# Two early weight pieces and a transpose moved ahead of the last product at each stage boundary, the second piece's low part on GpSimd behind a mixer

## The chip, the cores and the metric

The kernel runs on one core of one Trainium2 chip. The metric is the device time of one execution in microseconds (us). TensorE (PE) multiplies, VectorE (DVE), ScalarE (ACT) and GpSimd (POOL) do elementwise work, and SyncE (SP) issues the transfers from memory.

## The reference, cut to what matters

256 tokens of 1024 numbers pass through two blocks, each of two layers, each layer of three sub-stages: a gated feed-forward network, a mixer, and a second feed-forward network. Every sub-stage normalises its input, modulates it with numbers made from a condition vector `c`, and adds its gated result to `x`:

```python
def pre(h, j):
    return rmsnorm(h, norm_g[l, j]) * (1.0 + mod[:, j, 1]) + mod[:, j, 0]

x = x + 0.5 * (1.0 + mod[:, 0, 2]) * swiglu(pre(x, 0), ffn_wi[l, 0], ffn_wo[l, 0])
h = pre(x, 1)
...
x = x + (1.0 + mod[:, 1, 2]) * y
x = x + 0.5 * (1.0 + mod[:, 2, 2]) * swiglu(pre(x, 2), ffn_wi[l, 1], ffn_wo[l, 1])
```

`swiglu` is `(silu(gate) * up) @ wo` with a hidden width of 2816. The mixers are a gated linear recurrence, a differential attention, and (twice) a sparse attention beside a gated MLP. All is float32.

## The kernel before, in words

**Stages.** `PHASES` is twelve stages `(l, j)`: for each of the four layers a feed-forward stage (j = 0), a mixer (j = 1) and a feed-forward stage (j = 2). Between them lie eleven boundaries: four from a feed-forward stage into a mixer, four from a mixer into a feed-forward stage, and three from one feed-forward stage into the next.

**Weights.** A weight matrix comes in pieces of 128 x 2048 floats (1 MB). SP loads a piece in two halves into one of three slots of `raw` (`load`). ACT copies it, rounded, to `wH` (`cut`, L519), and DVE subtracts to get the low part `wL` (`cut`, L913), which frees the slot of `raw`. PE multiplies three times for each product (high by high, L1637; low by high, L1639; high by low, L1641). Pieces go through SP, ACT and DVE in one order. The very last piece of a feed-forward stage goes to buffers of its own, `lastH` and `lastL`.

**A feed-forward stage** has 11 chunks of 256 hidden units. In a turn PE multiplies by the first up piece, transposes the hidden values of the chunk before (`turn_hidden`, L1681), multiplies by the second up piece and then by the down piece, 72 products of 512 columns in all. In most turns of most stages DVE also makes four columns of later modulation from two further 1 MB transfers (`ada_products`, L926).

**A boundary.** `x` is held as two tiles of 128 tokens. The last four products of a stage end in the four banks of `PY`, two for each tile. DVE adds each bank into `x` (`output`, L985 and L986). For each tile ACT squares (`squares`, L541), DVE and ACT make `rstd` (`root`), and DVE multiplies an identity matrix with it (`scaled_identity`, L1011). PE then forms `x @ diag` in `turn_x` (L1648): eight float32 matmuls that transpose and scale at once, into `PY`. DVE (L1031) and ACT (L571) modulate the result, ACT rounds it to `xH` (L566) and DVE subtracts to `xL` (L1037). PE needs `xH`, `xL` and the two first pieces of the new stage to begin (`norm_and_first`); `turn_x(1)` stands behind the sixth of the eight products of tile 0. The first piece is cut at the end of the old stage, the second and the third within the boundary.

**What sets the order.** Every engine runs its program in order. Nothing is reordered at run time; each engine's function is written out by hand in its block (`sync`, `scalar`, `vector`, `tensor`), and semaphores join them. `s_split` counts finished low parts, `s_eaten` pieces that PE is done with, `s_xn` the scaled identities, `s_xt` half tiles transposed, `s_xl` finished quarters of `xL`.

**Memory.** `M` is an arena of 13312 words that the mixers use; in a feed-forward stage only its first 2048 words (`modf`) and `diag` behind them are in use, apart from the start.

## Time and profile before

| what | value |
|---|---|
| median of 3 runs | 2278.4 us (2277.99 to 2280.7) |
| the profiled execution's own time | 2280.97 us |
| its span | 2279.2 us |
| PE busy | 2169.8 us (95%) |
| PE weight loads busy | 1794.1 us (79%) |
| DVE busy | 1624.3 us (71%) |
| ACT busy | 1063.9 us (47%) |
| POOL busy | 0.2 us (0%) |
| granted TensorE clock, mean | 0.99 |
| transfers | 537.20 MB, mean 236 GB/s |
| chain that ended last | PE 86%, DVE 8%, ACT 4%, DMA 1%, issue 1% |

The span is the time from the first to the last recorded instruction; the own time is 1.8 us longer, and 2.6 us above the median of the three runs. Busy shares are averages over twelve stages.

### The profile page before, as it was taken

Reading aid. Unit: us, or ns where it says so; the run is one execution under the profiler, and the core shown is the slowest. Engines: PE = TensorE matmul, PEld = TensorE weight load, DVE = VectorE, ACT = ScalarE, POOL = GpSimd, SP = SyncE. Lnnn points to the kernel's source line nnn. Section 1 sums busy time; section 2 is a strip of 40 time slices with the busy share of each in tenths; the row PEclk is TensorE's granted clock in tenths of the full one; section 3 lists DMA queues with packets and bytes.
Section 4 is the critical chain, followed back from the end, with each engine's and each line's share of the span. In section 5 each row is a group of like instructions: output and inputs, shape, how many; then the busy total and the mean of one; then the engine's idle time right before and its main releaser. Section 6 shows DMA issues by size and latency. Waiting matters only on the chain.

```text
span 2279.2 us, 29533 instructions
## 1 busy us (share of the span) xinstructions
PE 2169.8 (95%) x10592; PEld 1794.1 (79%) x10592; DVE 1624.3 (71%) x2258; ACT 1063.9 (47%) x1267; POOL 0.2 (0%) x4
## 2 busy tenths in 40 slices
PE   3999989999999996999999999999999999999998
PEld 2888987788788874788788887778878888777887
DVE  6777767777787785677677766577767776657545
ACT  3344533534534465533543447653354344765334
POOL 0000000000000000000000000000000000000000
PEclk9999999999999997999999999999999999999999
DMA  7898524688688652398678863359857886344553
GB/s 310 317 336 321 211 88 147 237 310 316 225 327 318 240 183 76 132 339 303 213 282 307 313 224 130 131 185 341 302 212 281 308 311 225 132 131 147 194 192 130
DMA packets 128228, 537.20 MB, mean 236 GB/s; under 512 B 15024, under 2 KB 15760, under 8 KB 109200
## 3 DMA queue, kind: packets, MB, share of 16 engines
q1 hardware_dynamic: 128144, 536.06, 65.5%
q8 instruction: 55, 0.90, 0.2%
q14 instruction: 29, 0.24, 0.0%
HBM read 534.90 MB, written 1.10 MB: 235 GB/s over the span
## 4 chain that ended last, share of the span: by engine, by line
PE 86%; DVE 8%; ACT 4%; DMA 1%; issue 1%; SPq 0%; DVEq 0%; ACTq 0%
PE GU L1637 14%; PE GU L1641 14%; PE GU L1639 14%; PE PY L1637 11%; PE PY L1641 11%; PE PY L1639 11%; DVE wL L913 3%; PE TM L1681 1%; ACT wH L519 1%; PE PY L1945 1%; ACT M L571 1%; ACT xH L566 1%; DMA M<-in_ada_t 1%; PE PY L1648 1%; PE TM L1836 1%
## 5 line engine op out<-in xcount | busy, mean ns | idle before, releaser
L913 DVE TENSOR_TENSOR wL<-raw,wH 128x2048 fp32r<-128x2048 f32 x344 | 776.5, 2278 | 227.5 <-ACT wH L519 226.0
L519 ACT ACTIVATE wH<-raw 128x2048 fp32r<-128x2048 f32 x344 | 645.4, 1900 | 142.5 <-PE PY L1641 77.6
L1637 PE MATMUL GU<-wH,xH 128*128 128x512 f32 (+1 forms) x1584 | 627.6, 396 | 34.2 <-DVE xL L1037 30.8
L1641 PE MATMUL GU<-wH,xL 128*128 128x512 f32 (+1 forms) x1584 | 615.8, 389 | 0.0
L1639 PE MATMUL GU<-wL,xH 128*128 128x512 f32 (+1 forms) x1584 | 614.8, 388 | 0.0
L1637 PEld LDWEIGHTS GU<-wH,xH 128*128 128x128 f32 x1584 | 298.1, 188 | 100.4 <-issue 27.4
L1641 PEld LDWEIGHTS GU<-wH,xL 128*128 128x128 f32 x1584 | 297.9, 188 | 62.7
L1639 PEld LDWEIGHTS GU<-wL,xH 128*128 128x128 f32 x1584 | 298.4, 188 | 56.9
L599 ACT ACTIVATE hH<-TM 128x512 fp32r<-128x512 f32 x80 | 47.9, 598 | 589.3 <-PE TM L1681 589.1
L926 DVE CUSTOM_DVE_ANT_0 ada<-ada,cond 128x1024 f32<-128x1024 f32 x272 | 316.6, 1220 | 0.0
L1637 PE MATMUL PY<-wH,hH 128*128 128x512 f32 x640 | 198.6, 391 | 0.8 <-DVE wL L913 0.8
L1639 PE MATMUL PY<-wL,hH 128*128 128x512 f32 x640 | 197.2, 389 | 0.0
L1641 PE MATMUL PY<-wH,hL 128*128 128x512 f32 x640 | 197.2, 389 | 0.0
L1050 DVE TENSOR_TENSOR hL<-TM,hH 128x512 fp32r<-128x512 f32 x80 | 55.3, 691 | 195.6 <-ACT hH L599 195.0
L1637 PE MATMUL PY<-wH,xH 128*128 128x512 f32 x448 | 182.0, 406 | 7.9 <-ACT ada L858 3.0
L1641 PE MATMUL PY<-wH,xL 128*128 128x512 f32 x448 | 176.2, 393 | 0.0
L1639 PE MATMUL PY<-wL,xH 128*128 128x512 f32 x448 | 176.1, 393 | 0.0
L1637 PEld LDWEIGHTS PY<-wH,hH 128*128 128x128 f32 x640 | 119.0, 188 | 27.2 <-DVE wL L913 3.3
L1641 PEld LDWEIGHTS PY<-wH,hL 128*128 128x128 f32 x640 | 120.1, 188 | 25.1
L1639 PEld LDWEIGHTS PY<-wL,hH 128*128 128x128 f32 x640 | 120.1, 188 | 25.1
L1637 PEld LDWEIGHTS PY<-wH,xH 128*128 128x128 f32 x448 | 85.5, 191 | 28.8 <-issue 5.4
L1641 PEld LDWEIGHTS PY<-wH,xL 128*128 128x128 f32 x448 | 85.0, 190 | 18.8
(291 smaller groups left out, 1881.0 us busy)
## 6 DMA issues: line engine op xcount, KB each, us to landing
raw<-in_up_w SPq DMA_DIRECT2D x352, 512.0 KB, 6.1
ada<-in_ada_t SPq DMA_DIRECT2D x136, 1024.0 KB, 7.6
raw<-in_down_w SPq DMA_DIRECT2D x176, 512.0 KB, 4.7
raw<-in_c_w SPq DMA_DIRECT2D x96, 512.0 KB, 4.5
raw<-in_a_w SPq DMA_DIRECT2D x40, 512.0 KB, 4.6
raw<-in_b_w SPq DMA_DIRECT2D x32, 512.0 KB, 4.6
M<-in_ada_t SPq DMA_DIRECT2D x8, 1024.0 KB, 12.4
gB<-gates SPq DMA_DIRECT2D x12, 512.0 KB, 5.8
```

The costliest lines, as they stand in the source:

```text
L519: act.activation(wH[:, to, 0:words], raw[:, slot, 0:words], ACT.Copy).then_inc(s_high, 1)
L566: act.activation(xH[:, 2 * b:2 * b + 2, toks], modf[:, i, 2 * b:2 * b + 2, :], ACT.Copy).then_inc(s_xh, 1)
L571: ins = act.activation(modf[:, i, d, :], PT[:, i, d, :], ACT.Identity, bias=mod[:, m + d:m + d + 1], scale=scl[:, d:d + 1])
L599: act.activation(hH[:, :, :].rearrange("p f s -> p (f s)"), TM[:, 0, :], ACT.Copy).then_inc(s_hh, 1)
L913: dve.tensor_tensor(wL[:, to, 0:words], raw[:, slot, 0:words], wH[:, to, 0:words], ALU.subtract).then_inc(s_split, 1)
L926: ins = dve.tensor_tensor_reduce(w, w, cond[:, :], 1.0, 0.0, ALU.mult, ALU.add, acc[:, 2 * q + b:2 * q + b + 1])
L1050: dve.tensor_tensor(hL[:, :, :].rearrange("p f s -> p (f s)"), TM[:, 0, :], hH[:, :, :].rearrange("p f s -> p (f s)"), ALU.subtract).then_ ...
L1637: pe.matmul(outs[i], aH, wh[i], start=first, stop=False)
L1639: pe.matmul(outs[i], aH, wl[i], start=False, stop=False)
L1641: ins = pe.matmul(outs[i], aL, wh[i], start=False, stop=last)
L1648: ins = pe.matmul(PT[:, i, d, :], x[:, i, d * P:(d + 1) * P], diag[:, i, :], start=True, stop=True)
L1681: ins = pe.transpose(TM[:, 0, f * S + i * P:f * S + (i + 1) * P], sh[:, 1, i, f * P:(f + 1) * P], ident)
```

## The change

1. **Early pieces.** The first two pieces of the next stage get buffers `firstH`, `firstL` (two each) in the arena from word 3072 to 11264. In a feed-forward stage they are loaded and cut in the turns of chunks 4 and 7 (`EARLY`), as a fourth piece of that turn; behind a mixer's last piece they are cut at its end. The stage's third piece is now the one that is cut near the boundary (`cut_third`).
2. **GpSimd.** Behind a mixer the low part of the second early piece is a subtraction on POOL. DVE waits for it (`s_fl`) in the boundary and counts it in `s_split`.
3. **Transposes.** DVE scales `x` itself into `xn`, half a tile at a time (`scaled`), in place of an identity. `turn_x` is eight PE transposes of `xn`, with a wait for each half. `turn_x(0)` moves ahead of the last product of the old stage: before the last six matmuls of a feed-forward stage, or behind the first three of a mixer's last twelve.
4. **Order on DVE and ACT.** `output(1, 1)` comes behind the first two quarters of `xL` of tile 0; the squares, root and scaling of tile 1 follow tile 0's modulation. ACT rounds quarter 2 before it modulates the last two columns.
5. **Transfers.** `load_compression` of the last two mixers moves from before piece 4 to before piece 5 and waits until PE is done with the two early pieces, since it writes where they lie.

```diff
+FIRST_AT = 3 * D
+EARLY = (4, 7)
...
+        firstH, firstL = ([nc.alloc_sbuf_tensor_at(f"first{part}{q}", [P, PIECE], F32R,
+                                                   offset=arena_at + 4 * (FIRST_AT + (2 * q + k) * PIECE))
+                           for q in range(2)] for k, part in enumerate("HL"))
...
             def load_compression(i):
                 sp.wait_ge(s_x, NT * (3 * i + 7))
+                sp.wait_ge(s_eaten, first_eaten(i + 2))
...
-                if (l, j) == (0, 0):
-                    loop(1, 5, 1)
-                    late_constants()
...
+                for q, c in enumerate(EARLY):
+                    loop(done + 1, c - 1 - done, turns > 0, c0 + done)
+                    load_up(l, j, c, 0)
+                    if turns:
+                        load_ada(c0 + c - 1, 0)
+                    load_up(l, j, c, 1)
+                    if turns:
+                        load_ada(c0 + c - 1, 1)
+                    if after(l, j):
+                        load_first(after(l, j), q)
+                    load_down(l, j, c - 1)
+                    done = c
...
-            def scaled_identity(i):
-                dve.tensor_scalar(diag[:, i, :], ident, rstd[:, i:i + 1], None, ALU.mult).then_inc(s_xn, 1)
+            def scaled(i):
+                for h in range(2):
+                    half = slice(h * 512, (h + 1) * 512)
+                    dve.tensor_scalar(xn[:, i, half], x[:, i, half], rstd[:, i:i + 1], None, ALU.mult).then_inc(s_xn, 1)
...
-                    scaled_identity(0)
-                    outputs_1(before, pieces)
+                    scaled(0)
+                    wait_output_1(before, pieces, 0)
+                    output(1, 0)
...
+                    low(0)
+                    low(1)
+                    if before and i == 0:
+                        wait_output_1(before, pieces, 1)
+                        output(1, 1)
+                    if before == "mixer" and i == 0:
+                        t.next("piece")
+                        t.next(s_high)
+                        dve.wait_ge(s_fl, t.next(s_fl))
+                        dve.sem_inc(s_split, 1)
+                    low(2)
+                    low(3)
+                    if before and i == 0:
+                        root(1)
+                        scaled(1)
...
+                def turn(c, with_ada, q=None):
+                    cut()
+                    if with_ada:
+                        ada_products(0)
+                        ada_products(1)
+                        t.next(s_adafree, 2)
+                    if q is not None:
+                        cut_first(q)
+                    hidden_low()
...
+        @block.gpsimd
+        def _(pool):
+            for l, j in PHASES:
+                if j == 1 and after(l, j):
+                    pieces = 3 * NF * (2 * l + 1) + sum(PIECES[:l + 1])
+                    pool.wait_ge(s_high, pieces + 2)
+                    pool.tensor_tensor(firstL[1][:, :], raw[:, (pieces + 2) % RING, :], firstH[1][:, :], ALU.subtract
+                                       ).then_inc(s_fl, 1)
...
-                    ins = pe.matmul(PT[:, i, d, :], x[:, i, d * P:(d + 1) * P], diag[:, i, :], start=True, stop=True)
+                    if d % 4 == 0:
+                        pe.wait_ge(s_xn, t.next(s_xn))
+                    ins = pe.transpose(PT[:, i, d, :], xn[:, i, d * P:(d + 1) * P], ident)
...
+                down_last(1, 0)
+                if after(l, j):
+                    turn_x(0)
+                down_last(1, 1)
```

On DVE, at the first boundary (feed-forward stage into the recurrent mixer), the order before, from the scaled identity of tile 0 to that of tile 1:

```order
L1011 TENSOR_SCALAR M<-cst,rstd 128x128
L985 TENSOR_TENSOR xn<-PY,gB 128x512
L986 TENSOR_TENSOR x<-x,xn 128x512
L985 TENSOR_TENSOR xn<-PY,gB 128x512
L986 TENSOR_TENSOR x<-x,xn 128x512
L1031 TENSOR_SCALAR M<-PY,scl,mod 128x128 x4
L1037 TENSOR_TENSOR xL<-M,xH 128x2x128 x2
L913 TENSOR_TENSOR wL<-raw,wH 128x2048
L1037 TENSOR_TENSOR xL<-M,xH 128x2x128 x2
L951 TENSOR_SCALAR st<-ssq 128x1
```

The same stretch in the change (L1099 is `scaled`, L1066 and L1067 are `output`, L1122 and L1117 are the modulation and `xL`):

```order
L1099 TENSOR_SCALAR xn<-x,rstd 128x512 x2
L1066 TENSOR_TENSOR xn<-PY,gB 128x512
L1067 TENSOR_TENSOR x<-x,xn 128x512
L1122 TENSOR_SCALAR M<-PY,scl,mod 128x128 x4
L1117 TENSOR_TENSOR xL<-M,xH 128x2x128 x2
L1066 TENSOR_TENSOR xn<-PY,gB 128x512
L1067 TENSOR_TENSOR x<-x,xn 128x512
L1117 TENSOR_TENSOR xL<-M,xH 128x2x128 x2
L1032 TENSOR_SCALAR st<-ssq 128x1
```

One of the two outputs of tile 1 has moved from in front of the modulation to behind half of it, and the 2048-wide cut has left the stretch.

On PE, at the same boundary before, the end of the last product (L1637 to L1641 on `lastH`), the transposes of tile 0 and the first product of the new stage:

```order
L1637 MATMUL PY<-lastH,hHt 128x512
L1639 MATMUL PY<-lastL,hHt 128x512
L1641 MATMUL PY<-lastH,hLt 128x512
L1648 MATMUL PY<-M,x 128x128 x8
L1637 MATMUL GU<-wH,xH 128x512
```

And in the change (L1760 is `turn_x`, L1748 to L1752 the products):

```order
L1760 MATMUL PY<-cst,xn 128x128 x8
L1748 MATMUL PY<-lastH,hHt 128x512
L1750 MATMUL PY<-lastL,hHt 128x512
L1752 MATMUL PY<-lastH,hLt 128x512
L1748 MATMUL PY<-lastH,hHt 128x512
L1750 MATMUL PY<-lastL,hHt 128x512
L1752 MATMUL PY<-lastH,hLt 128x512
L1748 MATMUL GU<-firstH_49,xH 128x512
```

Six matmuls that stood before the transposes of tile 0 now stand behind them, and the first product reads the early pieces.

## Rows read from the trace of the kernel before

**Rows 1.** The page, busy time, share of the span, instructions: PE.
```profile
PE 2169.8 (95%) x10592; PEld 1794.1 (79%) x10592; DVE 1624.3 (71%) x2258; ACT 1063.9 (47%) x1267; POOL 0.2 (0%) x4
```
**Rows 2.** Waits, whole run: waiter <- waited for, us in total, times, longest.
```profile
PE GU L1637 <- DVE xL L1037: 30.8, 23, 9.6
```
**Rows 3.** Timeline of PE, first boundary: start us, us, instruction, idle before.
```profile
231.04 1.95 PE L1648 MATMUL PY<-M,x 128*128 128x128 f32 x16
234.42 0.47 PE L1637 MATMUL GU<-wH,xH 128*128 128x512 f32 x1 [1.43 <-DVE xL L1037]
...
237.90 0.47 PE L1637 MATMUL GU<-wH,xH 128*128 128x512 f32 x1 [0.51 <-DVE xL L1037]
...
239.36 1.95 PE L1648 MATMUL PY<-M,x 128*128 128x128 f32 x16
241.06 0.48 PE L1637 MATMUL GU<-wH,xH 128*128 128x512 f32 x1
```
**Rows 4.** Timeline of DVE, first boundary.
```profile
226.33 0.69 DVE L986 TENSOR_TENSOR x<-x,xn 128x512 f32<-128x512 f32 x1
...
228.49 0.29 DVE L1011 TENSOR_SCALAR M<-cst,rstd 128x128 f32<-128x128 f32 x1
229.88 0.69 DVE L985 TENSOR_TENSOR xn<-PY,gB 128x512 f32<-128x512 f32 x1 [1.10 <-PE PY L1641]
...
232.58 1.36 DVE L1031 TENSOR_SCALAR M<-PY,scl,mod 128x128 f32<-128x128 f32 x4
...
235.13 2.29 DVE L913 TENSOR_TENSOR wL<-raw,wH 128x2048 fp32r<-128x2048 f32 x1
...
240.45 1.37 DVE L1031 TENSOR_SCALAR M<-PY,scl,mod 128x128 f32<-128x128 f32 x4 [1.49 <-PE PY L1648]
```
**Rows 5.** Timeline of PE, first boundary out of a mixer.
```profile
402.48 1.95 PE L1648 MATMUL PY<-M,x 128*128 128x128 f32 x16
...
410.80 1.95 PE L1648 MATMUL PY<-M,x 128*128 128x128 f32 x16
...
419.99 0.47 PE L1637 MATMUL GU<-wH,xH 128*128 128x512 f32 x1 [0.41 <-DVE sh L1056]
```
**Rows 6.** Timeline of DVE, first boundary out of a mixer.
```profile
400.13 0.29 DVE L1011 TENSOR_SCALAR M<-cst,rstd 128x128 f32<-128x128 f32 x1
...
417.22 2.29 DVE L913 TENSOR_TENSOR wL<-raw,wH 128x2048 fp32r<-128x2048 f32 x1 [1.35 <-ACT wH L519]
```
**Rows 7.** Timeline of ACT, around the first boundary out of a mixer.
```profile
390.05 1.90 ACT L519 ACTIVATE wH<-raw 128x2048 fp32r<-128x2048 f32 x1
```
**Rows 8.** Timeline of PE, eight transposes by the identity inside the third mixer.
```profile
1492.75 1.03 PE L2037 MATMUL TM<-cst,xn 128*128 128x128 f32 x8
1493.54 0.48 PE L1637 MATMUL PY<-wH,xH 128*128 128x512 f32 x1
```
**Rows 9.** Groups by shape: busy us, mean ns, idle before.
```profile
L1417 DVE TENSOR_SCALAR M<-M,stu 128x256 f32<-128x256 f32 x32 | 9.1, 349 | 0.3
...
L1417 DVE TENSOR_SCALAR M<-M,stu 128x128 f32<-128x128 f32 x32 | 7.0, 282 | 0.3
```
**Rows 10.** Timelines of DVE, then PE, in a feed-forward turn with modulation columns.
```profile
1635.32 0.69 DVE L1050 TENSOR_TENSOR hL<-TM,hH 128x512 fp32r<-128x512 f32 x1 [2.55 <-ACT hH L599]
1637.13 4.49 DVE L913 TENSOR_TENSOR wL<-raw,wH 128x2048 fp32r<-128x2048 f32 x2 [1.11 <-ACT wH L519]
...
1634.41 0.48 PE L1637 MATMUL GU<-wH,xH 128*128 128x512 f32 x1
...
1639.97 0.62 PE L1637 MATMUL PY<-wH,hH 128*128 128x512 f32 x2
```
**Rows 11.** The same view, DVE, the turn with the angle arithmetic.
```profile
719.83 0.69 DVE L1050 TENSOR_TENSOR hL<-TM,hH 128x512 fp32r<-128x512 f32 x1 [0.20 <-ACT hH L599]
```
**Rows 12.** A stretch of one turn: PE, PEld, DVE, ACT, POOL busy, PEclk, DMA share, GB/s.
```profile
628.00:645.00 17.00, 17.00 (x79) 14.07 (x78) 13.96 (x15) 7.29 (x6) 0.00 (x0) 1.00 0.92 352
```
**Rows 13.** Timeline of PE, the first matmuls that read the compression weights, third mixer.
```profile
1359.86 7.17 PE L2061 MATMUL PY<-M 128*33 128x128 f32 x64
```

More of the change, by code:

```diff
@@ L535, in squares @@
                     act.wait_ge(s_in, 16)
[L536 to L543 removed]
+                square_half(i, 0, first)
+                square_half(i, 1, first).then_inc(s_ss, 1)
             def root(i):
@@ L2197, in _ @@
                     nsa(l)
+                before = "mixer" if j == 1 else "ffn"
 def table():
```

299 lines of the change are left out of this document (177 added, 122 removed).

## The prediction
> **What bounds the kernel now.** I read four views in this order. The page's busy times say that PE works in 95% of the span [rows 1], so a change can win only by taking work from PE or by closing its gaps. The waits name one gap that recurs: PE stood 30.8 us in 23 places for `xL`, the low part of a stage's input [rows 2]. One of the 23 is the start of the program (9.65 us); the other 22 are two at each of the eleven boundaries. The timeline of PE at the first boundary shows both, 1.43 us behind the transposes of tile 0 and 0.51 us four products later [rows 3]. All eleven look alike to 0.1 us. The timeline of DVE shows what PE waits for [rows 4]: two outputs of tile 1 stand in front of the modulation, and a 2.29 us cut stands between quarters of `xL`. The same rows show PE's own work for the change of stage: `turn_x` takes 1.70 us (239.36 to 241.06) [rows 3], twice a boundary. In a turn of a feed-forward stage PE goes without a gap, a product of 512 columns each 0.23 us (24 from 1634.41 to 1639.97) [rows 10].
>
> **The transposes.** Eight transposes by the identity go in 0.79 us (1492.75 to 1493.54) [rows 8], against 1.70 for the eight scaling matmuls, which the trace counts as sixteen: 0.91 us less each, two a boundary.
>
> **A boundary behind a feed-forward stage (7 of them) [rows 3, 4].** Before, the last product ended at 231.04 and tile 1 of the new stage began at 241.06 + 6 x 0.23 = 242.4. Now:
> - `scaled(0)` starts where the identity was scaled, 228.49. Rows of 256 and 128 columns take 349 and 282 ns [rows 9], so 512 should take some 0.48 us, and the two halves are ready by about 229.4. That is 0.6 us more of DVE, in an idle 1.10 us in front of the next output.
> - PE is at `turn_x(0)` at 231.04 - 6 x 0.23 = 229.7, needs no wait, and is done with it and the last six matmuls at 231.8.
> - DVE starts `output(1, 0)` at 229.88 as before. A pair of multiply and add takes (232.58 - 229.88)/2 = 1.35 us, so the modulation starts at 231.2 and not 232.58. From there to the first product it was 234.42 - 232.58 = 1.84 us: PE begins at 233.1, with an idle 1.3 us in front of it that stays.
> - Six products (18 matmuls, 4.2 us) end at 237.3. `output(1, 1)` stands where the cut stood, 2.55 us behind the modulation's start, and ends at 235.1; the third quarter of `xL` is ready by 235.6, before PE wants it at 235.9. The 0.51 us wait goes.
> - From the last add of tile 0 to its scaling it was 228.49 - 227.02 = 1.5 us, so `scaled(1)` starts at 236.6 and its halves are ready at 237.1 and 237.5: just in time. `turn_x(1)` ends at 238.1 and two products at 239.4. The modulation followed half the transposes by 0.24 us (240.45 - 239.36 less 0.85), which makes its start 237.9 and the first product of tile 1 239.7, with some 0.3 us of wait.
> In sum 242.4 - 239.7 = **2.7 us** a boundary, 7 x 2.7 = 18.9 us.
>
> **A boundary behind a mixer (4) [rows 5, 6].** Before, tile 1 began at 410.80 + 1.70 + 1.4 = 413.9. Now `scaled(0)` starts at 400.13, its halves are ready at 400.6 and 401.0, and PE, which comes to `turn_x(0)` at 402.48 - 9 x 0.23 = 400.4, waits 0.3 us in all. The output in front of the modulation starts behind `scaled(0)`, at 401.0, the modulation at 402.4, the first product at 404.2, the sixth ends at 408.4. `output(1, 1)` ends at 406.3, `scaled(1)` is ready from 408.2, tile 1 starts at 410.8. That is **3.0 us**, 4 x 3.0 = 12.0.
>
> **The first turn.** In each feed-forward stage PE then waited 0.4 us for `sh` (419.99) [rows 5], because ACT and DVE first cut the third piece (417.22) [rows 6]. Behind another feed-forward stage that cut is now over before the boundary; behind a mixer ACT has made its part before the modulation, where an idle stretch took the second piece's cut, and DVE's part ends at 415.4, before PE is done with tile 1 at 416.4. 7 x 0.4 = 3.0 us (the first stage keeps its wait). In that first stage a cheaper `turn_x(1)` (0.91) stands against two scalings that are 0.6 us longer and in front of DVE's start; I take nothing, with 1 us either way.
>
> **The early turns (14, two in each of seven stages).** The cut moves, it isn't new: all pieces are cut once as before. But its new place is a turn in which DVE has 2.55 us idle in front of `hL` and 1.11 in front of the down piece [rows 10]. The extra subtraction takes 2.29 [rows 4] and fits in the first with 0.26 to spare; ACT's extra 1.9 us comes while ACT waits for `turn_hidden`. In one turn the angle arithmetic has left only 0.20 [rows 11]: DVE is 2.1 us late, the next idle takes 1.1, the cut ends at 1639.42 in place for a product at 1639.97 and gives 0.55 more, and PE loses 0.4. Transfers: six 1.05 MB pieces in a turn of 16.8 us ask for 374 GB/s, where the busiest turn shows 352 at a share of 0.92 [rows 12]. The 0.4 MB that doesn't fit is 1.1 us of lateness; the turns around ask 312 and take it back, and a piece is cut some 6 us before PE uses it. I take 0.9 us of loss in all. If this cover went, each early turn would cost up to the 2.29 us of its cut, 32 us in all.
>
> **The subtraction on GpSimd (4).** No row shows POOL at such work. From below its price is nearest to ACT's copy of the same piece, 1.90 us [rows 7]. From above, it starts when ACT is done with its second early copy (390.05 + 2 x 1.90 = 393.9), and DVE asks for it behind `output(1, 1)` at 406.3: up to 12.4 us cost nothing, and from there each us costs one. I take the nearest row of the same operation, DVE's 2.29 us [rows 4]; the term is nothing from 1.90 to 12.4. The Trainium skill's GPSIMD Engine Reference (Elementwise, side-by-side cycle accounting) gives 4497 ns for an add of this size on GpSimd and 2293 on VectorE, and advises against GpSimd for elementwise work; VectorE's figure is this trace's, and by the other the sum stays as it is. `load_compression` now waits on SP until PE has done tile 1, at about 1338; 2.1 MB at the 352 GB/s of rows 12 take 6 us, and PE reads them at 1359.9 [rows 13]. The small piece queued behind it lands by about 1347 and is read by PE at about 1353. Nothing.
>
> **The sum.** 18.9 + 12.0 + 3.0 - 0.9 = 33.0 us. Against the profiled execution's own time of 2280.97 that gives 2248.0. Its time is 2.6 above the median of the runs; on the median's scale, which is what is predicted, 2278.4 - 33.0 = **2245.4 us**.
>
> **Rivals.**
> - *DVE pays for GpSimd's work.* The add of tile 0's second half lies near GpSimd's subtraction. If that add and the one before were each twice their 0.69 us, `scaled(0)` and all behind it would come 0.7 to 1.4 us later at four boundaries: 3 to 6 us, 2248 to 2251. For it: GpSimd did nothing before, so no row denies it. Against: GpSimd should be done before most of these adds. The page named above (Specifications) says that GpSimd shares its SBUF interfaces with VectorE, with contention for instructions that have two SBUF inputs, which these adds have.
> - *Only PE's own work goes.* If the waits merely move (for the halves of `xn`, for `output(1, 0)`), what is left is 22 x 0.91 = 20.0 plus 3.0 less 0.9: 2256. For it: my timeline leaves only 0.2 us between `scaled(1)` and PE. Against: two 1.35 us outputs become one before the modulation.
> - *The early turns hold PE up, slower than before.* The place is the chain of transfer, cut and modulation products in chunks 4 and 7. If a sixth piece delays the turn by its whole transfer, 1.05 MB at 312 GB/s or 3.4 us, and nothing is taken back, 14 turns cost 47 us: 2245 + 47 = 2292. It decides from 33.9/14 = 2.4 us a turn. For it: the share of 0.92. Against: the idle times above, and three turns of lower demand between the two.
> - *The transposes are no cheaper in their place.* Against it stand rows 8, of the same operation on the same `xn`; with 1.70 us kept it would be 2265.
>
> **How the numbers follow.** The forecast as worked out gets 0.73, contention 0.10, PE's work alone 0.11, dear transposes 0.01, the slower case 0.04, and 0.01 a loss that just eats the gain. A measurement tells about 0.2% (4.6 us) from no change. All but the last two are faster by more: faster 0.95, same 0.01, slower 0.04. The range goes up to 2258, past the case of PE's work alone, and down to 2238: the mixers begin with two cuts less on ACT and DVE and with 2 MB of transfers in hand, and one or two of their own waits of 1 to 2 us may shrink at each of four.
>
> **What the changed profile would show.** `turn_x` with eight records in 0.8 us; PE's wait for `xL` at about 1.3 us once a boundary behind a feed-forward stage, 0.6 behind a mixer, and no 0.5; no wait for `sh` at the first turn except in the first stage; POOL with four instructions; PE without gaps in chunks 4 and 7. Gaps there would make the prediction wrong, as would a wait of DVE for POOL, or adds above 0.69 us while POOL is busy.

## The result, and the profile after

The changed kernel takes 2266.47 us (median of four runs, 2264.77 to 2267.65) against 2278.19 us for the kernel before on the same chip: a ratio of 0.9946, 95% interval 0.9928 to 0.9963. It is faster, by 11.7 us where 33.0 were forecast, and 2266.5 lies outside the range of 2238 to 2258. The profiled execution has a span of 2265.9 us, 13.3 less than before.

Four lines of the page after (busy time per engine; tenths of the granted clock in 40 slices; SP's queue) answer to [rows 1]:

```profile
PE 2153.6 (95%) x10400; PEld 1769.7 (78%) x10400; DVE 1642.7 (72%) x2278; ACT 1070.9 (47%) x1267; POOL 19.2 (1%) x8
...
PEclk9999999999999997899999999999999999999999
...
HBM read 534.90 MB, written 1.10 MB: 237 GB/s over the span
...
PE 80%; DVE 10%; DMA 4%; ACT 4%; issue 2%; SPq 1%; ACTq 0%; DVEq 0%
```

POOL's 19.2 us are four subtractions, 4.8 us each. In the chain that ended last PE fell from 86% to 80%, while DMA rose from 1% to 4%: waits have come in that were not there before. A third of these 4% are one item, the write `gates<-gT` (1.3%), which comes back below. The waits of PE name them, against [rows 2]:

```profile
PE PY L1760 <- DVE xn L1099: 33.4, 5, 27.5
PE GU L1748 <- DVE xL L1117: 18.9, 12, 11.9
...
PE TM L1832 <- DVE sh L1158: 6.6, 5, 2.3
PE PY L1748 <- DVE wL L988: 4.7, 7, 1.5
```

`xL` fell from 23 places to 12, as forecast (11.9 us of the 18.9 is the program's start). Two lines are new and one has grown. Leaving out the start (27.5), PE waits 5.9 us in four places for the scaled tile `xn`; 6.6 us in five places, at the end of a stage, for `sh`; and 4.7 us in seven places for `wL` in the first turn, where before it waited 0.8 us in one place for `wL` and 3.5 us in eight for `sh`.

**An account by segment.** Each stage was cut at three events of PE's timeline that both kernels have: each `turn_hidden` and the first `turn_tile`. Profiled spans, after less before, in us:

| segment | forecast | measured |
|---|---|---|
| start to the first `turn_hidden` | 0 | -0.6 |
| stage end to the next `turn_hidden` of a feed-forward stage, three without a mixer | -9.4 | -9.6 |
| the same with a mixer between, four | -24.5 | -16.1 |
| first turn to the second `turn_hidden`, eight stages | 0 | +3.8 |
| the other turns | +0.9 | +2.0 |
| last `turn_hidden` to `turn_tile(0)`, eight stages | 0 | +7.2 |
| sum | -33.0 | -13.3 |

Four rows miss: the mixers, the first turn, the other turns and the end of a stage. For the first turn's growth and the end of a stage the prediction had no term at all. A boundary between feed-forward stages came out to 0.1 us: 3.13, 3.21 and 3.25 us for 2.7 + 0.43. PE's timeline at the first boundary, against [rows 3] (start, duration, idle time before and its releaser):

```profile
232.77 1.03 PE L1760 MATMUL PY<-cst,xn 128*128 128x128 f32 x8
...
236.05 0.50 PE L1748 MATMUL GU<-firstH,xH 128*128 128x512 f32 x1 [0.86 <-DVE xL L1117]
...
240.41 1.09 PE L1760 MATMUL PY<-cst,xn 128*128 128x128 f32 x8
```

From the first turn to the first product are 3.28 us, with one wait of 0.86 where there were 1.43 and 0.51. The eight transposes take 0.79 us (to the next product, at 233.56) and 0.85 us (to 241.26), as forecast. So it is a coincidence that the measured 2266.5 lies beside the 2265 of the fourth rival, in which they would have kept their 1.70.

### The profile page after: what moved, and what is told of

It is laid out like the page before. It is cut to its first block, busy times and chain, and to the rows that moved or that the text cites. A ratio compares the mean times of both kernels' runs of the same rounds, so it can differ in the third digit from the quotient of the medians.

```text
span 2265.9 us, 28331 instructions
## 1 busy us (share of the span) xinstructions
PE 2153.6 (95%) x10400; PEld 1769.7 (78%) x10400; DVE 1642.7 (72%) x2278; ACT 1070.9 (47%) x1267; POOL 19.2 (1%) x8
## 4 chain that ended last, share of the span: by engine, by line
PE 80%; DVE 10%; DMA 4%; ACT 4%; issue 2%; SPq 1%; ACTq 0%; DVEq 0%
PE GU L1748 14%; PE GU L1752 13%; PE GU L1750 13%; PE PY L1748 10%; PE PY L1752 10%; PE PY L1750 10%; DVE wL L988 2%; ACT wH L561 2%; DMA gates<-gT 1%; DVE ada L1007 1%; PE TM L1797 1%; DVE x L1067 1%; DMA raw<-in_up_w 1%; PE PY L2080 1%; DMA M<-in_ada_t 1%
## 5 line engine op out<-in xcount | busy, mean ns | idle before, releaser
L988 DVE TENSOR_TENSOR wL<-raw,wH 128x2048 fp32r<-128x2048 f32 (+1 forms) x322 | 726.8, 2277 | 262.6 <-ACT wH L561 261.6
L561 ACT ACTIVATE wH<-raw 128x2048 fp32r<-128x2048 f32 (+1 forms) x322 | 604.2, 1900 | 219.6 <-DMA raw<-in_up_w 79.4
L1748 PE MATMUL GU<-wH,xH 128*128 128x512 f32 (+1 forms) x1408 | 555.8, 395 | 13.5 <-DVE xL L1117 11.9
L1752 PE MATMUL GU<-wH,xL 128*128 128x512 f32 (+1 forms) x1408 | 546.9, 388 | 0.0
L1750 PE MATMUL GU<-wL,xH 128*128 128x512 f32 (+1 forms) x1408 | 545.7, 388 | 0.0
L1748 PEld LDWEIGHTS GU<-wH,xH 128*128 128x128 f32 x1408 | 264.9, 188 | 66.2 <-issue 12.2
L1752 PEld LDWEIGHTS GU<-wH,xL 128*128 128x128 f32 x1408 | 264.6, 188 | 55.6
L1750 PEld LDWEIGHTS GU<-wL,xH 128*128 128x128 f32 x1408 | 265.1, 188 | 51.2
L1748 PE MATMUL PY<-wH,hH 128*128 128x512 f32 x640 | 198.8, 392 | 4.7 <-DVE wL L988 4.7
L1752 PE MATMUL PY<-wH,hL 128*128 128x512 f32 x640 | 197.1, 389 | 0.0
L1748 PE MATMUL PY<-wH,xH 128*128 128x512 f32 x448 | 183.3, 409 | 7.9 <-ACT ada L932 3.0
L1752 PE MATMUL PY<-wH,xL 128*128 128x512 f32 x448 | 177.6, 396 | 0.0
L1748 PEld LDWEIGHTS PY<-wH,hH 128*128 128x128 f32 x640 | 118.9, 188 | 31.8 <-DVE wL L988 7.3
L1752 PEld LDWEIGHTS PY<-wH,hL 128*128 128x128 f32 x640 | 120.1, 188 | 25.2
L1748 PEld LDWEIGHTS PY<-wH,xH 128*128 128x128 f32 x448 | 86.3, 193 | 28.0 <-issue 5.4
L1752 PEld LDWEIGHTS PY<-wH,xL 128*128 128x128 f32 x448 | 85.8, 191 | 19.2
## 6 DMA issues: line engine op xcount, KB each, us to landing
M<-in_ada_t SPq DMA_DIRECT2D x8, 1024.0 KB, 12.4
```

Source lines behind the costliest of these rows:

```text
L561: act.activation(wH[:, to, 0:words], raw[:, slot, 0:words], ACT.Copy).then_inc(s_high, 1)
L988: dve.tensor_tensor(wL[:, to, 0:words], raw[:, slot, 0:words], wH[:, to, 0:words], ALU.subtract).then_inc(s_split, 1)
L1748: pe.matmul(outs[i], aH, wh[i], start=first, stop=False)
L1750: pe.matmul(outs[i], aH, wl[i], start=False, stop=False)
L1752: ins = pe.matmul(outs[i], aL, wh[i], start=False, stop=last)
```

## The mixers: who holds whom

Behind the first mixer DVE and POOL show this (DVE's timeline, then POOL's, then PE's; [rows 5, 6] before):

```profile
395.30 4.57 DVE L1041 SCALAR_TENSOR_TENSOR scl<-mod,vec 128x8 f32<-128x8 f32 x1
399.90 0.69 DVE L1066 TENSOR_TENSOR xn<-PY,gB 128x512 f32<-128x512 f32 x1
...
394.94 4.91 POOL L1736 TENSOR_TENSOR firstL<-raw,firstH 128x2048 fp32r<-128x2048 f32 x1 [394.49 <-ACT firstH L574]
...
404.66 1.09 PE L1760 MATMUL PY<-cst,xn 128*128 128x128 f32 x8 [1.51 <-DVE xn L1099]
```

`scl` (L1041) is an instruction over 8 columns, 0.16 us where GpSimd is idle. Here it takes 4.57 us and ends at 399.87, 0.02 after POOL's (399.85). All outputs stand behind it. Behind the second mixer it is the same (4.56 us). The instruction in front of `scl` on DVE is the subtraction for the first early piece, with two operands in SBUF as well:

```profile
393.09 2.29 DVE L1001 TENSOR_TENSOR firstL<-raw,firstH 128x2048 fp32r<-128x2048 f32 x1 [0.57 <-ACT firstH L574]
```

It ends 0.4 us after POOL has started. POOL takes 4.91 us here and behind the second mixer, and 4.62 and 4.61 behind the other two, where it starts as DVE's subtraction ends: the 0.3 us look like the same hold in the other direction, which no run tests by itself. Behind the third POOL starts just after `scl`, and another instruction is long (DVE's timeline, then POOL's):

```profile
1495.66 0.16 DVE L1041 SCALAR_TENSOR_TENSOR scl<-mod,vec 128x8 f32<-128x8 f32 x1
1497.01 0.69 DVE L1066 TENSOR_TENSOR xn<-PY,gB 128x512 f32<-128x512 f32 x1 [1.19 <-PE PY L1752]
1497.73 3.16 DVE L1067 TENSOR_TENSOR x<-x,xn 128x512 f32<-128x512 f32 x1
...
1495.72 4.62 POOL L1736 TENSOR_TENSOR firstL<-raw,firstH 128x2048 fp32r<-128x2048 f32 x1 [561.26 <-ACT firstH L574]
```

The multiply runs beside POOL in its usual 0.69 us; the add ends at 1500.89, its own half microsecond after POOL's end at 1500.34. Behind the fourth mixer the add takes 3.47. PE waits for `xn` 1.51, 1.25, 1.59 and 1.55 us. Two edits test it: no work on GpSimd, and twice the work.

**Run 1: the low part of both early pieces on DVE.**

```diff
                 low_group(1)
                 cut_first(0)
+                cut_first(1)
...
-                        dve.wait_ge(s_fl, t.next(s_fl))
-        @block.gpsimd
```

> Edit: behind a mixer the second early piece's low part is a third cut on VectorE (2.29 us) in front of the boundary, and GpSimd does nothing. Theory (a VectorE instruction is held for as long as GpSimd's subtraction runs, 4.57 us at 395.30 in the changed kernel): the 8-column instruction at that place falls back to 0.16 us, the first output starts some 2 us earlier, PE's wait of 1.2 to 1.6 us at turn_x(0) behind a mixer falls under 0.5 us, and the time falls by 4 to 5 us, to about 2262. Rival (VectorE is short of time there, and GpSimd takes 2.29 us off it): the waits grow by up to 2.29 us a boundary and the time rises by up to 9 us, to 2275.

Measured: 2259.41 us, ratio 0.9900 (0.9884 to 0.9917), faster than the change by some 10 us by the ratios and 7 us by the spans, more than the 4 to 5 expected. PE waits 1.1 us for `xn` behind mixers in place of 5.9:

```profile
PE PY L1748 <- DVE xn L1099: 28.3, 4, 27.2
```

`scl` is at 0.16 us in all twelve places. The low part that was given to GpSimd to spare DVE 2.29 us had cost DVE 4.4 us of standing behind each of the first two mixers and 2.5 and 2.8 behind the others. These waits are 4.8 us of the gain; the mixer segments as a whole are 7.6 us shorter, the rest in the first two, whose noise is described below.

**Run 2: GpSimd's subtraction made twice, one behind the other.**

```diff
                     pool.tensor_tensor(firstL[1][:, :], raw[...], firstH[1][:, :], ALU.subtract
+                                       ).then_inc(s_pp, 1)
+                    n = (l + 1)
+                    pool.wait_ge(s_pp, n)
+                    pool.tensor_tensor(firstL[1][:, :], raw[...], firstH[1][:, :], ALU.subtract
                                        ).then_inc(s_fl, 1)
```

> Edit: GpSimd does its subtraction twice, one behind the other. Theory (VectorE held by GpSimd): VectorE gets in at most one instruction between the two, so PE's wait at turn_x(0) behind a mixer grows from 1.2 to 1.6 us by most of another 4.9 us, and the time rises by 12 to 20 us, to about 2280 to 2286. Rival (VectorE's long instruction has another cause, GpSimd only happens to end with it): GpSimd is done at about 405 in place of 400, before VectorE asks for its result at about 410, and the time stays at 2266.5 within 2.

Measured: 2284.61 us, ratio 1.0015 (1.0005 to 1.0025): 15.7 us slower than the change by the ratios, within the 12 to 20 expected, for four further subtractions of 4.6 to 4.9 us. Its timelines of POOL and DVE behind the first mixer:

```profile
397.42 4.90 POOL L1737 TENSOR_TENSOR firstL<-raw,firstH 128x2048 fp32r<-128x2048 f32 x1 [396.97 <-ACT firstH L575]
402.40 4.58 POOL L1741 TENSOR_TENSOR firstL<-raw,firstH 128x2048 fp32r<-128x2048 f32 x1
...
397.78 4.57 DVE L1042 SCALAR_TENSOR_TENSOR scl<-mod,vec 128x8 f32<-128x8 f32 x1
402.38 0.69 DVE L1067 TENSOR_TENSOR xn<-PY,gB 128x512 f32<-128x512 f32 x1
403.10 4.42 DVE L1068 TENSOR_TENSOR x<-x,xn 128x512 f32<-128x512 f32 x1
```

The second subtraction holds another instruction. It isn't the next on DVE: the multiply at 402.38 runs beside it in its usual 0.69 us, and the add at 403.10 takes 4.42 in place of 0.69. The multiply reads `PY`, in PSUM, and `gB`; the add, and `scl`, read two operands in SBUF. Such an instruction isn't slowed by a share, it stands still until GpSimd's has ended: `scl` and the add end 0.03 and 0.54 us behind POOL's instructions (402.32 and 406.98).

The Trainium skill has this rule on its page "SBUF — State Buffer" (SBUF: two separate sides): VectorE and GpSimd take a shared pair of ports as an exclusive lock for a whole instruction, VectorE's instructions with two SBUF inputs among those that need it, and the loser waits. This trace agrees, with 4.57 and 4.42 us of standing still for 0.16 and 0.69 of work, and with the multiply from PSUM that goes on.

**Run 3: the same subtraction in eight instructions of 256 columns.**

```diff
-                    pool.tensor_tensor(firstL[1][:, :], ...).then_inc(s_fl, 1)
+                    for n in range(8):
+                        part = slice(256 * n, 256 * (n + 1))
+                        ins = pool.tensor_tensor(firstL[1][:, part], raw[...], firstH[1][:, part], ALU.subtract)
+                    ins.then_inc(s_fl, 1)
```

> Edit: GpSimd's subtraction as eight of 256 columns. If VectorE is held for one GpSimd instruction at a time, its instructions get in between the eight and each waits at most some 0.7 us: the wait at turn_x(0) falls to about 0.5 us and the time to about 2263. If it is held while GpSimd has anything to do, nothing changes (2266.5). If the eight cost GpSimd much more than 4.9 us in all and each holds VectorE, the time rises.

Measured: 2256.65 us, ratio 0.9892 (0.9876 to 0.9909), some 10 to 12 us faster than the change where 3 to 4 were expected. GpSimd takes longer in all, 6.82 us, and DVE hardly stands:

```profile
391.31 6.82 POOL L1738 TENSOR_TENSOR firstL<-raw,firstH 128x256 fp32r<-128x256 f32 x8 [390.86 <-ACT firstH L574]
...
391.65 0.70 DVE L1041 SCALAR_TENSOR_TENSOR scl<-mod,vec 128x8 f32<-128x8 f32 x1
392.39 0.69 DVE L1066 TENSOR_TENSOR xn<-PY,gB 128x512 f32<-128x512 f32 x1
393.11 1.17 DVE L1067 TENSOR_TENSOR x<-x,xn 128x512 f32<-128x512 f32 x1
...
398.47 1.09 PE L1763 MATMUL PY<-cst,xn 128*128 128x128 f32 x8 [0.39 <-DVE xn L1099]
```

`scl` waits out one short instruction (0.70), the add another (1.17), and PE is held 0.39 us. The third and the fourth mixer segment are now 6.3 us shorter each than before, for the forecast's 2.7 + 3.0 + 0.43 = 6.1; with the change they were 4.88 and 4.84. The seven segments with a boundary add up to 34.8 us less than before, for 33.9 forecast. Where the clock is steady the timeline that the prediction worked out was right once the hold was gone. The first two mixers, with 7.8 and 4.8 us, scatter about the 6.1, so that the closeness of the sum is in part luck.

The first two mixer segments are noisier, since PE's granted clock is at its lower level (1.2 GHz) in parts of both mixers in every kernel, before too, mostly behind idle times of 2 us and more. In the changed kernel the first matmul behind such an idle of 2.37 us, at 392.57, and the six after it follow each other at 0.43 to 0.59 us in place of 0.23. The lost share of the clock adds up to 28.8 us of the profiled execution of the change, 22.9 before, 22.9 in run 1 and 20.4 in run 3. The four executions of the change show a mean clock of 0.987 to 0.990, so this is no constant cost of the change: it is worth up to some 6 us in this profile, and of the median it explains nothing for certain.

## The end of a stage: a transfer, an order, and a queue

With the change ACT cuts the stage's third piece just ahead of the last two `silu_tile`. ACT's timeline at the end of the first stage:

```profile
219.97 1.91 ACT L561 ACTIVATE wH<-raw 128x2048 fp32r<-128x2048 f32 x1 [3.73 <-DMA raw<-in_a_w]
221.79 0.36 ACT L667 ACTIVATE sh<-GU 128x256 f32<-128x256 f32 x1
```

and PE's:

```profile
222.66 0.44 PE L1832 MATMUL TM<-cst,sh 128*128 128x128 f32 x2 [2.30 <-DVE sh L1158]
```

ACT stands 3.73 us for a transfer, with the silu that PE needs behind it. Before, a cut stood in the same place, of the new stage's first piece; it waited 2.26 us and was over by 218.8, 3.1 us earlier, with an idle time of 0.12 us at PE (0.9 of the 3.1 us are the stage's own lateness by then).

Why the transfer is late stands in the chain that ended last (start, duration, what):

```profile
204.10 7.36 DMA gates<-gT
...
211.48 0.33 SPq L401
...
212.32 7.62 DMA raw<-in_a_w
...
219.97 1.91 ACT wH L561
```

`gates<-gT` is a write from SBUF to memory, 8 KB here and 4 KB in other stages, with the row that scales the outputs. L401 is `gate_in`, which reads the row back, spread over 128 partitions (0.5 MB). SP waits in front of it until the write has landed, and the third piece's transfer stands behind it in SP's order. Before, the same wait was over 4.41 us after the write's issue:

```profile
203.24 4.41 DMA gates<-gT
```

From the write's issue to that of the read are 4.1 to 4.6 us in all eight stages before. With the change they are 5.1 to 7.4 in five stages, the five in which PE waits for `sh`, and 4.1 to 4.3 in the other three. The two runs below take away the order on ACT, or SP's wait in front of the piece.

**Run 4: silu first, and the third piece's cut behind it on ACT and DVE.**

```diff
-                if after(l, j):
-                    cut_third(3)
                 silu_tile(0)
                 high_tile(0)
+                if after(l, j):
+                    cut_third(3)
                 silu_tile(1)
```

> Edit: in a feed-forward stage's last turn the third piece of the next stage is cut behind tile 0's silu and hidden values and no longer before them, on ScalarE and VectorE. Theory (PE's waits of 2.3, 1.4, 1.6, 0.5 and 0.8 us there come from ScalarE, which stands in its queue for the third piece's transfer): these five waits, 6.7 us in all, go to under 0.2 us each, and the time falls by 4 to 6.5 us, to about 2261. Rival (the cut only moves its wait to the next place, silu of tile 1 or turn_x(0)): the time falls by less than 2 us.

Measured: 2263.34 us, ratio 0.9922 (0.9906 to 0.9939). The waits at the end of a stage are gone in all eight stages (the segment is at 5.9 us everywhere), 7.4 us in sum, and yet the kernel is only some 5 us faster. PE now waits longer behind the mixers, 2.91 us at the first:

```profile
401.90 1.97 PE L1760 MATMUL PY<-cst,xn 128*128 128x128 f32 x8 [2.91 <-DVE xn L1099]
```

In this execution PE's clock stayed high behind the same idle of 2.37 us in the mixer, so that PE came sooner to the same held DVE: the wait is 2.91 us there, 1.40 more than in the changed kernel, and the seven slow matmuls account for as much (7 x 0.2).

**Run 8: the gate's read, with SP's wait for the write, behind the next stage's third piece.** What I took for the load's own time when I wrote the expectation (204.10 to 211.48 in the change, 203.24 to 207.66 before) is SP's wait: it runs from the issue of the write to the issue of the read. The read itself takes 5.7 us from issue to landing, and 5.8 before.

```diff
                 load_down(l, j, NF - 1)
-                gate_in(l, j)
+                if after(l, j) is None:
+                    gate_in(l, j)
...
+                    if n == 2:
+                        gate_in(l, 0)
...
+                if j == 0 and l:
+                    load_up(l, j, 1, 0)
+                    gate_in(l - 1, 2)
```

> The changed kernel, but the load of the gate's row (0.5 MB spread over 128 partitions) is issued behind the next stage's third piece and not in front of it. Theory: in the last turns of a feed-forward stage the transfers are late, since two early pieces more have been asked for by then and the gate's load (204.10 to 211.48 in the changed kernel, to 207.66 before) stands in front of the third piece that ACT waits for at 219.97. With the load out of the way the third piece lands some 1.5 to 3 us earlier, PE's waits at the end of a stage (2.30, 1.38, 1.63, 0.54, 0.77) fall to below 0.5 each: 4 to 6 us faster, ratio 0.992 to 0.993. Rival: the lateness is of all transfers in that stretch, whatever their order; then the waits stay, or the outputs wait for the gate in their place, and the ratio stays 0.9946 or rises.

Measured: 2258.58 us, ratio 0.9904 (0.9886 to 0.9922), faster than the change by 9.6 us by the ratios and 8.6 by the spans, where 4 to 6 were expected. 7.0 of it are the end segments, 2.2 lie in the segments with a boundary. The end segments add up to what they were before (+0.2 us), and ACT waits 0.16 us in place of 3.73:

```profile
217.28 1.92 ACT L572 ACTIVATE wH<-raw 128x2048 fp32r<-128x2048 f32 x1 [0.16 <-DMA raw<-in_a_w]
```

The third piece is issued at 208.86 in place of 211.85. The wait for the write is still there, 6.81 us from its issue to that of the read, but the third piece no longer stands behind it. So the lateness is that of SP's queue in front of the piece, and it costs PE only through the order on ACT; either edit removes the same 7 us. The run moves the wait and the read of 0.5 MB together. That it is the wait is read from the chain: the piece's issue moved by 3.0 us and ACT's cut by 2.7 (219.97 to 217.28).

## The turns

**Run 7: the first turn's modulation products behind the down piece's cut.** In the first turn of six stages PE waits 0.56 to 1.53 us for the down piece's low part (`wL`, the fourth line of the waits above).

```diff
+                if turns:
+                    cut()
+                    hidden_low()
+                    cut()
+                    ada_products(0)
+                    ada_products(1)
...
+                    cut()
+                    hidden()
```

> The changed kernel, but in a stage's first turn with modulation columns VectorE does its four products behind the cut of the down piece and not in front. Theory: the new PE wait of 0.56 to 1.53 us for the low part of the down piece in the first turn (six stages, 4.4 us in sum) comes from these products standing in front of the cut; they go and the time falls by 3 to 4.5 us, ratio 0.9925 to 0.9935. Rival: the wait is for ACT or for the transfer of the piece, which the products only hide: then the wait stays at 0.5 us or more and the ratio stays 0.9946. A second rival: hidden_low comes in front too and shortens nothing, but the products now hold up the second turn's cut by 4.9 us of DVE: waits move there, and the ratio is 0.9946 or above.

Measured: 2298.31 us, ratio 1.0077 (1.0058 to 1.0097), 30 us slower than the change. The first turn takes 18.45 us (17.7 with the change, 16.8 without a wait), the second 20.5. My second rival was nearest, but its place is another: `hidden` stands behind the products now.

```profile
438.38 2.29 DVE L988 TENSOR_TENSOR wL<-raw,wH 128x2048 fp32r<-128x2048 f32 x1
...
440.58 0.68 DVE L1148 TENSOR_TENSOR sh<-sh,GU 128x512 f32<-128x512 f32 x1
```

In the changed kernel this `sh` is made 11.8 us after the turn's first low part began (434.63 less 422.83), here 15.1 us after (440.58 less 425.48). Moving 4.6 us of DVE past a deadline only moved the wait to the next product that PE needs.

**Run 9: two of the four products behind `hidden`.**

```diff
+                    cut()
+                    ada_products(0)
+                    hidden_low()
+                    cut()
+                    cut()
+                    hidden()
+                    ada_products(1)
```

> The changed kernel, but in a stage's first turn with modulation columns VectorE does two of its four products in front of hidden_low, as now, and the other two behind the product of sh, in the idle time that stands in front of the second turn's first cut (2.48 us idle at 437.86 in the changed kernel, two products take 2.3). Theory: the four products in a row (4.6 us) are what makes the down piece's low part late in the first turn; with 2.3 us less in front of it the wait of 0.56 to 0.60 us goes in five stages and that of 1.53 in one: 4.4 us faster, ratio 0.9925 to 0.9935. What the run before this one showed (all four behind the cut: +0.8 us in the first turn and +3.8 in the second, since sh was late) is against it only if two products behind sh hold up the second turn's cut: then waits of up to 1 us appear there and the ratio is 0.994 or above.

Measured: 2264.23 us, ratio 0.9934 (0.9917 to 0.9951), about 2.7 us faster by the ratios and within their intervals, where 4.4 were expected. All first turns are at 16.8 us (6.3 us in sum), but each second turn takes 17.4 to 18.0 (0.6 to 1.2 more, 4.2 with the other turns). ACT there waits for transfers:

```profile
442.06 1.92 ACT L561 ACTIVATE wH<-raw 128x2048 fp32r<-128x2048 f32 x1 [0.80 <-DMA raw<-in_down_w]
444.60 1.92 ACT L561 ACTIVATE wH<-raw 128x2048 fp32r<-128x2048 f32 x1 [0.62 <-DMA raw<-in_up_w]
```

These transfers were issued late. The chain that ended last runs through the moved products:

```profile
432.53 1.14 DVE ada L1007
...
433.84 0.33 SPq L462
...
434.44 0.33 SPq L378
```

L462 loads the next modulation piece into a buffer that the two moved products must free first, and the weight pieces stand behind it on SP. It is issued 10.6 us after the turn's first transpose here (423.23), 4.0 us with the change (429.87 less 425.88). Meanwhile the DMA share is 0.64 (425 to 435) and then 0.96. Of the 6.3 us, two thirds were given back one turn later, through SP's order and not because memory was busy.

**The constants.** Two turns of the first stage take 17.94 and 17.35 us for 16.81. The change also moves `late_constants`, six transfers of tables and norms, from behind chunk 5's loads into the turn of the first early piece; the description ahead of the prediction leaves this out, and so did the prediction. In the window 108 to 116 us the DMA share is 1.03, where 0.83 stood before. Run 12, below, moves them one turn later.

## What the transposes and their place are worth

**Run 5: the scaling matmuls again, in the new places.**

```diff
-                    dve.tensor_scalar(xn[:, i, half], x[:, i, half], rstd[:, i:i + 1], None, ALU.mult).then_inc(s_xn, 1)
+                dve.tensor_scalar(diag[:, i, :], ident, rstd[:, i:i + 1], None, ALU.mult).then_inc(s_xn, 2)
...
-                    ins = pe.transpose(PT[:, i, d, :], xn[:, i, d * P:(d + 1) * P], ident)
+                    ins = pe.matmul(PT[:, i, d, :], x[:, i, d * P:(d + 1) * P], diag[:, i, :], start=True, stop=True)
```

> The changed kernel, but turn_x is again eight matmuls of x by the identity scaled with rstd, in the new places; nothing else moves. Forecast's term: the eight transposes cost PE 0.79 to 0.85 us where the scaling matmuls cost 1.70, so 22 x 0.91 = 20 us come back: ratio to the kernel before about 1.003 (against 0.9946 for the change), and turn_x shows 16 records in 1.7 us. DVE gets back 2 x 0.49 - 0.28 = 0.7 us for each tile, so that where PE waits for DVE anyway (behind the mixers) a part of the 0.91 is given back: down to 15 us. Rival: PE's time for turn_x lies in waits for DVE at most boundaries, and the change costs less than 8 us.

Measured: 2274.15 us, ratio 0.9969 (0.9958 to 0.998): 5 us slower than the change by the ratios, 8.3 by the spans, where I expected 15 to 20. The rival (less than 8) holds, by the spans just about.

```profile
232.97 1.95 PE L1759 MATMUL PY<-M,x 128*128 128x128 f32 x16
...
236.25 0.50 PE L1747 MATMUL GU<-firstH,xH 128*128 128x512 f32 x1
...
240.49 2.05 PE L1759 MATMUL PY<-M,x 128*128 128x128 f32 x16
...
242.30 0.47 PE L1747 MATMUL GU<-firstH,xH 128*128 128x512 f32 x1
```

From the first turn to the first product are again 3.28 us: the 0.9 us of dearer work fills exactly the 0.86 that PE waited for `xL`. Only the second turn's saving is in the time: 0.96 us from its start to the next product (1.81 against 0.85), of which about 0.6 is left at a boundary between feed-forward stages (0.55 to 0.62). Behind the mixers the comparison is not clean: in this run `scl` is held behind all four (4.56 to 4.57 us), and PE waits 8.4 us there for 5.9.

**Run 6: the turn of tile 0 behind the last product again.**

```diff
                 down_last(1, 0)
-                if after(l, j):
-                    turn_x(0)
                 down_last(1, 1)
+                if after(l, j):
+                    turn_x(0)
```

At a mixer it goes behind the last twelve matmuls in the same way.

> The changed kernel, but the turn of tile 0 stands behind the last product of the stage again, as before the change, and not six matmuls ahead of its end (at a mixer nine). Nothing of PE's work changes, so all that can change is the wait behind the turn. Forecast's theory: behind a feed-forward stage the modulation starts after output(1, 0) at all events, some 1.3 us behind the turn; the wait for xL (0.86 us now) takes 0.2 to 0.5 of the 1.4 us that the turn comes later: 7 x 0.9 = 6 us lost at most, 0 if DVE sets the pace. Behind a mixer the turn already waits 1.5 us for xn, so the move costs nothing there and the wait shrinks to nothing. In sum 0 to 6 us slower than the changed kernel: ratio 0.9946 to 0.997. Rival: the early turn is what all of the gain at the boundaries hangs on; then 11 x 1.4 = 15 us are lost and the ratio is 1.001.

Measured: 2272.07 us, ratio 0.9962 (0.995 to 0.9975), some 3.6 us slower, inside the 0 to 6 expected. A boundary between feed-forward stages is 0.4 to 0.5 us longer: DVE sets the pace and the early turn hides little.

## Putting it together

**Run 10: GpSimd in eight pieces, the gate later, the first turn's products two and two.**

> Three edits at once: GpSimd's subtraction in eight instructions of 256 columns, the gate's load behind the next stage's third piece, and the first turn's products two and two. Each takes away one of the losses: alone the first gave 0.9892, the second 0.9904, where the change gave 0.9946. If the losses are separate, the ratio is 0.9946 - 0.0054 - 0.0042 - 0.0018 = 0.983, 2240 us: all of the forecast's 33 us and some more. If the lower clock of some runs is what the first two had in common (the clock was 0.99 in both and 0.987 with the change), they don't add up and the ratio is 0.987 to 0.989.

Measured: 2251.33 us (2250.7 to 2252.27), ratio 0.9876 (0.9859 to 0.9892); 0.983 was wrong. Added by segment, the parts hold: against the change the boundaries give 9.6 us, the ends 7.4 and the first turns 6.3, and the other turns take 5.4. It was the sum of the ratios that failed. Runs 3 and 8 each count a share of a few us that both have against the change's own runs (the first mixer is 5.0 and 1.6 us shorter in them), and the first turns' gain is mostly given back.

**Run 11: the same without GpSimd** (the edit of run 1 in place of run 3's).

> The same with VectorE making the low part of the second early piece, and nothing on GpSimd. Theory: the subtraction on VectorE (2.29 us at each of four stages) sits in front of the scale and output(0, 0) and is over before PE needs them in three of four boundaries (waits 0.73, 0, 0, 0 in the run with this edit alone): within 2 us of the kernel with eight pieces on GpSimd, ratio 0.983 to 0.985. Rival: with PE no longer held up elsewhere, DVE's 2.29 us come out at all four boundaries: 0.986.

Measured: 2251.36 us, ratio 0.9872 (0.9856 to 0.9889): no difference from run 10, though both are slower than expected. In this kernel nothing that can be measured is gained by GpSimd; in eight pieces it only does no harm.

**Run 12: run 10, with `late_constants` one turn later.**

```diff
                     if (l, j) == (0, 0) and q == 0:
+                        loop(done + 1, 1, turns > 0, c0 + done)
                         late_constants()
+                        done += 1
```

> The kernel with three edits (0.9876), and late_constants, six transfers that the change moved into the turn of the first early piece (chunk 4 of the first stage), one turn further back, to where nothing else is added. Theory: the two turns behind it took 18.05 and 17.34 us for 16.81, because in them the pieces are late: the window 108 to 116 us of the changed kernel has a DMA share of 1.03. With the constants a turn later both turns fall to 16.9 or less: 1.0 to 1.8 us faster, ratio 0.987. Rival: the early piece alone is what makes the turn late (in no other stage does it, but only there are modulation columns of 1024 cut and the ring not yet ahead): the turns keep their 1.8 us.

Measured: 2249.78 us (2248.62 to 2253.17), ratio 0.9873 (0.9856 to 0.9889); the medians differ by 1.6 us, which these runs can't tell from nothing, but the two turns fall from 18.05 and 17.34 to 16.80 and 16.81, and one turn later 17.21 appears. In the window 108 to 116 us the DMA share is still 1.00, so that share alone doesn't tell whether a turn is late. The kernel has the lowest median of the study; by its ratio it is 16.6 us faster than the change and level with runs 10 and 11:

```profile
PE PY L1787 <- DVE xn L1112: 28.4, 5, 27.1
...
PE GU L1775 <- DVE xL L1130: 19.0, 12, 11.9
...
PE PY L1775 <- DVE wL L1001: 3.0, 7, 0.9
```

No wait for `sh` at a stage's end is left, and 1.3 us for `xn` behind mixers.

## Why the prediction was wrong

The sign was right, and so were the boundaries' timelines; the time was 21 us off because work was costed where it lay and not for what stood beside and behind it. Of the 19.7 us by the profiled spans, the mixers are 8.4, the ends of stages 7.2, the first turns 3.8 and the other turns 1.1, less 0.8 in the other segments.

- **Boundary behind a feed-forward stage, 7 x 2.7, and the first turn's 0.43.** Right: 3.13 to 3.25 us in sum for 3.13, where both could be measured without a mixer. The first wait was 0.86 us for my 1.3, the second went.
- **Boundary behind a mixer, 4 x 3.0.** Right without the hold (run 3), 1.3 us too much at each of the last two with it. (The term's own working gives 413.9 less 410.8 = 3.1.) The first two mixer segments fall short by 3.4 and 2.5 us, 1.2 to 1.5 of it the waits for `xn`; how much of the rest is the clock's stays open. The step that failed is "The subtraction on GpSimd": "up to 12.4 us cost nothing". The duration was taken at 2.29 us and measured 4.61 to 4.91, which alone would have cost nothing, as the bound said. What costs is that DVE stands still meanwhile. My rival on contention had the right pair of engines, but it priced two adds at twice their 0.69 us, which is what sharing would cost; a hold to the end of GpSimd's instruction cost 2.5 and 2.8 us on an add, and 4.4 on `scl`, 0.16 us long, which I hadn't looked at. I also had GpSimd "done before most of these adds", because I gave it half its time; it ends at 399.85 behind the first mixer, just as the outputs begin. The wait is 1.25 to 1.59 us at PE for my 0.3, and 2.91 with a high clock.
- **The early turns, 0.9 us.** 12 of the 14 turns are free as forecast, a sixth transfer and a cut in each. The angles' turn lost 0.23 for my 0.4. The two that cost 1.7 us are not of the early pieces alone but of `late_constants`, which I hadn't seen move (run 12).
- **The end of a stage: no term.** The cut that stands ahead of the last silu on ACT was costed as unchanged, since before a cut stood there too; 7.2 us, next to the mixers' 8.4 the largest miss. That cut had waited 2.26 us for its transfer already, with no slack left that I had looked for, so whatever made the transfer later had to show on PE. What did was SP's wait for the gate's small write in front of it, 7.4 us for 4.4. Runs 4 and 8 each remove all of it. Why the write lands later stays open; the down piece's transfers issued just ahead of it land later too, 6.8 us after their issue for 4.2.
- **The first turn.** The 0.43 us wait went as forecast, and PE then met the next of DVE's results 0.6 us too early (1.53 in one stage): +3.8 us, more than the 3.0 gained. "3.0 us" should have been close to nothing: DVE's chain from tile 1's silu through a cut, four products and another cut is some 12 us long, and a PE that starts sooner only waits for its end. Run 7 and run 9 show both ends of that chain: with all four products moved the next `hidden` is late, with two moved the first turns are at 16.8.
- **The clock.** No term; the profile shows some 6 us more lost to the lower level, the four executions no clear difference.
- **"22 x 0.91" as a price of PE's work** (the second rival's step) is wrong too: run 5 puts the transposes at 5 to 8 us. At least half of that work lies in a wait.

What stays open is which share of the 21 us on the medians is the clock's, and whether a second turn can be had at 16.8 us in run 9's order, if the modulation buffers were freed or asked for in another order; no run tries it.

## What to carry to other kernels

Before an elementwise operation is given to GpSimd, look at which DVE instructions will lie beside it: one with two operands in SBUF stands until GpSimd's instruction is over, however small it is; short GpSimd instructions bound the hold. When a cut or a copy that waits for a transfer is moved on an in-order engine, list what stands behind it and ask when the transfer lands, with every transfer and every wait in front of it on the queue that issues it. A queue that waits for a small write to land delays all that it issues afterwards. A wait that is removed gives back only the distance to the next result on the same chain: find that result first.

## What the runs showed of the hardware that was not expected

- A GpSimd subtraction of 128 x 2048 floats, 4.6 to 4.9 us, holds a DVE instruction with two SBUF operands to its end (0.16 us became 4.57, 0.69 became 4.42), and not one that reads PSUM beside SBUF (0.69 stayed 0.69). In eight instructions it takes 6.4 to 6.8 us, and a DVE instruction is held by some 0.5 us at a time.
- A write of 4 or 8 KB to memory held the queue that waited for it for 4.1 to 4.6 us before, and for 5.1 to 7.4 us in five of eight stages with the change.
- A hold on DVE and a slow PE hide each other: the same 4.57 us cost PE 1.51 us where its products had just gone at 0.43 us each, and 2.91 where they went at 0.23.
